# A chunked RWKV-7 recurrence with its short sequences packed four to a chunk, and the work that needs no state moved under the triangular inversion

**Profile.** One profiled execution on the slowest core, in us unless ns is written; L12 is line 12 of the kernel. 1 busy time (PEld: TensorE's weight loads), 2 busy tenths in 40 slices (PEclk: granted clock), 3 DMA queues, 4 the chain that ended last, 5 costly groups with the idle time before them and its releaser, 6 DMA issues. The chain is left out here.

```text
span 2499.8 us, 53899 instructions
## 1 busy us (share of the span) xinstructions
PE 2122.2 (85%) x23313; PEld 1441.6 (58%) x23313; DVE 618.8 (25%) x1304; ACT 366.5 (15%) x906; POOL 105.3 (4%) x182
## 2 busy tenths in 40 slices
PE   7979498888799998987642895799999999999975
PEld 4745355444477776664432784566686666667643
DVE  2023254343200001032357333221112111111103
ACT  2014132222100001111010110121111011001101
POOL 0000111221000000000100000000000000000001
PEclk9989699899899999977856666899999999999987
DMA  7247799999712313563001003197997879899795
GB/s 260 101 168 285 228 297 313 302 332 299 269 68 101 126 59 101 179 218 120 15 18 26 10 2 88 63 350 303 344 346 270 338 292 373 330 354 383 295 403 180
DMA packets 290386, 538.07 MB, mean 215 GB/s; under 512 B 33077, under 2 KB 83122, under 8 KB 290156
## 3 DMA queue, kind: packets, MB, share of 16 engines
q1 hardware_dynamic: 276982, 493.14, 56.2%
q0 software_dynamic: 12960, 41.43, 4.8%
q10 hardware_dynamic: 214, 0.13, 0.0%
HBM read 520.82 MB, written 13.83 MB: 214 GB/s over the span
## 5 line engine op out<-in xcount | busy, mean ns | idle before, releaser
L2179 PE MATMUL PS<-moe_ring,moe_X 128*32 128x256 f32 (+1 forms) x5376 | 293.2, 368 | 26.3 <-DMA moe_ring<-in_moe_w 19.8
L415 PE MATMUL PS<-H,w_ring 128*128 128x320 f32 (+1 forms) x1008 | 282.8, 444 | 31.1 <-DMA w_ring<-in_w_in_odd 17.6
L2199 PE MATMUL PS<-moe_ring,moe_HT 128*32 128x256 f32 x4224 | 261.6, 381 | 1.6 <-DVE moe_Y L2434 1.3
L415 PEld LDWEIGHTS PS<-H,w_ring 128*128 128x128 f32 (+1 forms) x1008 | 194.7, 194 | 115.7 <-DMA w_ring<-in_w_in_odd 17.9
L2179 PEld LDWEIGHTS PS<-moe_ring,moe_X 128*32 128x32 f32 x5376 | 179.9, 112 | 125.2 <-issue 22.2
L2179 PE MATMUL PS<-moe_ring,H 128*32 128x256 f32 (+1 forms) x3840 | 205.7, 361 | 3.6 <-issue 2.8
L1145 PE MATMUL PS<-H,ffn_ring 128*128 128x320 f32 x704 | 191.7, 436 | 3.5 <-ACT H L240 3.5
L2199 PEld LDWEIGHTS PS<-moe_ring,moe_HT 128*32 128x32 f32 x4224 | 143.9, 111 | 64.8 <-issue 5.1
L833 PE MATMUL PS<-ident,KV 128*128 128x128 f32 x832 | 123.3, 313 | 65.6 <-DVE KTT L917 20.4
L2179 PEld LDWEIGHTS PS<-moe_ring,H 128*32 128x32 f32 x3840 | 131.6, 110 | 66.2 <-issue 4.4
L1145 PEld LDWEIGHTS PS<-H,ffn_ring 128*128 128x128 f32 x704 | 134.8, 192 | 60.1 <-issue 4.9
(11 more groups left out here) (451 smaller groups left out, 2098.9 us busy)
## 6 DMA issues: line engine op xcount, KB each, us to landing
moe_ring<-in_moe_w SPq DMA_DIRECT2D x168, 1024.0 KB, 10.4
moe_ring<-in_moe_w SPq DMA_DIRECT2D x40, 2048.0 KB, 15.5
ada_ring<-in_ada_w SPq DMA_DIRECT2D x24, 2048.0 KB, 14.8
KV<-in_cache_win_kv SPq DMA_DIRECT2D x128, 256.0 KB, 8.3
KV<-in_cache_moba_kv POOLq DMA_DIRECT2D x128, 256.0 KB, 6.5
KV<-in_cache_moba_kv SPq DMA_DIRECT2D x128, 256.0 KB, 8.7
ffn_ring<-in_ffn_w SPq DMA_DIRECT2D x14, 2048.0 KB, 13.1
moe_ring<-in_moe_w SPq DMA_DIRECT2D x32, 512.0 KB, 8.5
```

Source lines behind the costliest of these rows:

```text
L415: last = pe.matmul(PS[0:width, banks[g % B], 0:TOK], RING[:, n % R, k, m:m + width], rhs[:, k, :], start=(k == 0), stop=(k == KT - 1))
L2179: mm = pe.matmul(PS[32 * j:32 * j + 32, i % 2, 0:2 * w].rearrange("p (a n) -> p a n", a=2), X[:, k, UNIT * u:UNIT * (u + 1)], RING[:, slot ...
L2199: mm = pe.matmul(PS[32 * g:32 * g + 32, 3, 0:256], HT[:, i % 2, 32 * j:32 * j + 32], rows[:, 256 * g:256 * (g + 1)], start=(j == 0), stop= ...
```

**Old kernel.**

| | us |
|---|---|
| median of three runs (lowest, highest) | 2518.68 (2517.49, 2525.24) |
| the profiled execution's own time | 2501.28 |
| its span | 2499.8 |
| TensorE matmuls busy | 2122.2 (85%) |
| VectorE busy | 618.8 (25%) |
| ScalarE busy | 366.5 (15%) |
| GpSimd busy | 105.3 (4%) |

**Reference program.**

```python
def rwkv7_scan(r, w, k, v, kk, a, s0):
    def step(s, inp):
        r_t, w_t, k_t, v_t, kk_t, a_t = inp
        sa = jnp.einsum('bhvk,bhk->bhv', s, -kk_t)
        s = (s * w_t[:, :, None, :] + sa[..., None] * (kk_t * a_t)[:, :, None, :]
             + v_t[..., None] * k_t[:, :, None, :])
        return s, jnp.einsum('bhvk,bhk->bhv', s, r_t)
```

**Modification.** The 64 sample tokens become two chunks of four samples each, so there are 10 chunks and 80 systems instead of 16 and 128; a second mask keeps tokens of different samples apart. The padding and the clearing of the padded buffers go. Products that need no state (keys with queries, transposes of keys and values, the masked values product, and the samples' start states) are done for all chunks before the steps, while VectorE inverts; the copies out of PSUM for these are ScalarE's, and the masks VectorE's ahead of the inversion. The 8 steps now carry only the prompt's chunk; the samples' remaining products are put into the gaps of steps 0 to 6, 16 products at a time in two places per step. A sample's own update takes only its 8 rows of the keys, by a copy with a row mask. The samples' states are turned and stored during steps 5 and 6. In the cut below, lines that go and stand in the functions above are left out.

```diff
 CH = 32
-NCH = SEQ // CH + NB
...
-                gp.memset(AR[:], 0.0).then_inc(zeroed, 1)
-                gp.memset(BK[:], 0.0).then_inc(zeroed, 1)
-                gp.memset(VS[:], 0.0).then_inc(zeroed, 1)
...
-                dve.wait_ge(zeroed, 4)
+                dve.wait_ge(zeroed, 1)
...
-                dve.tensor_copy(prompt_slots(VS, None), prompt_of(v))
-                dve.tensor_copy(sample_slots(VS, None), samples_of(v))
-                    dve.tensor_tensor(prompt_slots(buf, which), prompt_of(x), prompt_of(y), ALU.mult)
-                    dve.tensor_tensor(sample_slots(buf, which), samples_of(x), samples_of(y), ALU.mult)
+                    dve.tensor_tensor(buf[:, :, :, which, :], chunks_of(x), chunks_of(y), ALU.mult)
...
+        NQ, NPC, PACKS, STEPS = NCH * NH, SEQ // CH, NS // CH, SEQ // CH
+        EACH = CH // DT
+        UB, WB_ = (SCR[0:NQ, a].rearrange("q (s t) -> q s t", t=CH) for a in range(2))
+        TB = SCR[0:NQ, 2]
+        BKM = SCR[0:64].rearrange("p a n -> p (a n)").rearrange("p (b n) -> p b n", n=512)
+        SN = SO[:, 1:]
+        GE, BKN, VV = sb("GE", [64, NCH, NH, 64]), sb("BKN", [64, NCH, 512]), sb("VV", [64, NCH, 512])
+        ARS = sb("ARS", [P, 4, NB, CH])
...
+                sp.dma_start(GM[:], io["chunk_mask"]).then_inc(masks_in, 16)
+                sp.dma_start(ROWS[:], io["sample_rows"]).then_inc(masks_in, 16)
...
+                sp.wait_ge(so_out, 4)
+                sp.dma_start(io["rwkv_sample"].rearrange("b (i g) v k -> (g v) b i k", g=2), SO[:, 1:]).then_inc(stored, 16)
                 sp.wait_ge(so_out, 5)
...
+            @block.gpsimd
+            def _(gp):
+                gp.memset(ARS[:], 0.0).then_inc(ars_zero, 1)
+                gp.wait_ge(ars_zero, 1)
+                for j in range(EACH):
+                    own = slice(DT * j, DT * j + DT)
+                    gp.tensor_copy(ARS[:, :, j::EACH, own], AR[:, :, NPC:NCH, 0, own]).then_inc(ars_set, 1)
...
             @block.tensor
             def _(pe):
-                pe.wait_ge(loaded, 16 * NB + 16)
...
+                for pair in range(NCH // 2):
+                    if pair == 1:
+                        pe.wait_ge(m_out, 6)
+                    if pair >= 2:
+                        pe.wait_ge(g_out, 2 * (pair - 1))
+                    for c in range(2 * pair, 2 * pair + 2):
+                        for h in range(NH):
+                            at = (c % 2) * 256 + h // 2 * 64
+                            mm = pe.matmul(PS[0:64, (6, 4)[pair % 2] + h % 2, at:at + 64], BK[lo(h), h // 2, c].rearrange("p a t -> p (a t)"),
+                                           AR[lo(h), h // 2, c].rearrange("p a t -> p (a t)"), start=True, stop=True)
+                    mm.then_inc(g_done, 1)
...
+                pe.wait_ge(st_set, 4)
+                for c in range(NCH + 1):
+                    if c < NCH:
+                        if c >= 2:
+                            pe.wait_ge(bkn_out, c - 1)
+                            pe.wait_ge(vv_out, c - 1)
+                        for i in range(4):
+                            mm = pe.transpose(PS[0:64, c % 2, i * P:(i + 1) * P], BK[:, i, c].rearrange("p a t -> p (a t)"), ident[:])
+                        mm.then_inc(bkn_done, 1)
+                        for i in range(4):
+                            mm = pe.matmul(PS[CH:2 * CH, 2 + c % 2, i * P:(i + 1) * P], VS[:, i, CH * c:CH * (c + 1)], ident[:], start=True, stop=True)
+                        mm.then_inc(vv_done, 1)
+                    if c:
+                        a = c - 1
+                        if a == 0:
+                            pe.wait_ge(g_out, NCH)
+                        if a >= 2:
+                            pe.wait_ge(r0_out, a - 1)
+                        pe.wait_ge(vv_out, a + 1)
+                        for h in range(NH):
+                            mm = pe.matmul(PS[0:CH, 4 + a % 2, h * 64:(h + 1) * 64], GE[CH:2 * CH, a, h, 0:CH], VV[CH:2 * CH, a, h * 64:(h + 1) * 64],
+                                           start=True, stop=True)
+                        mm.then_inc(r0_done, 1)
+                pe.wait_ge(ars_set, EACH)
+                for p in range(PACKS):
                     for h in range(NH):
+                        at = p * 256 + h // 2 * HD
+                        for j in range(EACH):
+                            b = EACH * p + j
+                            mm = pe.matmul(PS[0:CH, 6 + h % 2, at:at + HD], ARS[lo(h), h // 2, b, :], ST[lo(h), 1 + b, h // 2, :],
+                                           start=(j == 0), stop=(j == EACH - 1))
+                mm.then_inc(sb2_done, 1)
+                def solve(c, bank):
                     for h in range(NH):
+                        mm = pe.matmul(PS[0:CH, bank, h * 64:(h + 1) * 64], UU[:, c * NH + h, :], VV[0:CH, c, h * 64:(h + 1) * 64], start=True, stop=True)
+                    return mm
+                def sample_y1(first):
...
+                            mm = pe.matmul(PS[lo(h), 6, at:at + DT], ST[lo(h), 1 + b, h // 2, :], AR[lo(h), h // 2, NPC + b // EACH, 1, own], start=True, stop=True)
+                    return mm
+                def sample_y2():
...
+                            mm = pe.matmul(PS[lo(h), 7, at:at + CH], VV[:, NPC + p, h * 64:(h + 1) * 64], GE[:, NPC + p, h, CH:2 * CH], start=True, stop=True)
+                    return mm
+                def sample_update(n):
...
+                            mm = pe.matmul(PS[lo(h), 6 + n % 2, at:at + HD], BKM[:, b, h * 64:(h + 1) * 64], VV[:, NPC + b // EACH, h * 64:(h + 1) * 64],
+                                           start=True, stop=True)
+                    return mm
+                def sample_states(n):
...
+                            mm = pe.matmul(PS[lo(h), 6 + n % 2, at:at + HD], ST[lo(h), 1 + b, h // 2, :], ident[lo(h), lo(h)], start=True, stop=True)
+                    return mm
+                def samples_first(s):
+                    if s == 0:
+                        pe.wait_ge(sb2_out, 4)
+                        for p in range(PACKS):
+                            solve(NPC + p, 6 + p).then_inc(sc_done, 1)
+                    if s == 1:
+                        sample_y1(2)
+                    if s == 2:
+                        sample_y1(6).then_inc(sy1_done, 1)
+                    if s == 3:
+                        pe.wait_ge(sy1_out, 1)
+                        pe.wait_ge(bkm_set, NB)
+                        sample_update(0).then_inc(supd_done, 1)
...
+                    if s == 6:
+                        pe.wait_ge(so_out, 1)
+                        sample_states(2).then_inc(so_turned, 1)
+                def samples_second(s):
+                    if s == 0:
+                        pe.wait_ge(su_set, 2)
+                        sample_y1(0)
+                    if s == 1:
+                        sample_y1(4)
+                    if s == 2:
+                        sample_y2().then_inc(sy2_done, 1)
...
+                    if s == 6:
+                        pe.wait_ge(so_out, 2)
+                        sample_states(3).then_inc(so_turned, 1)
+                pe.wait_ge(st_zero, 1)
+                pe.wait_ge(bkn_out, NCH)
+                pe.wait_ge(vv_out, NCH)
+                pe.wait_ge(r0_out, NCH)
+                for s in range(STEPS):
+                    if s:
+                        pe.wait_ge(st_done, s)
                     for h in range(NH):
+                        mm = pe.matmul(PS[0:CH, h % 2, h // 2 * 64:(h // 2 + 1) * 64], AR[lo(h), h // 2, s, 0, :], ST[lo(h), 0, h // 2, :], start=True, stop=True)
+                    mm.then_inc(b2_done, 1)
+                    if s:
+                        pe.wait_ge(y1_out, s)
+                    for h in range(NH):
+                        mm = pe.matmul(PS[lo(h), 4, h // 2 * CH:(h // 2 + 1) * CH], ST[lo(h), 0, h // 2, :], AR[lo(h), h // 2, s, 1, :], start=True, stop=True)
+                    mm.then_inc(y1_done, 1)
+                    if s == 0:
                         pe.wait_ge(moved, 64)
+                    pe.wait_ge(rh_set, 2 * (s + 1))
+                    solve(s, 2).then_inc(c_done, 1)
+                    samples_first(s)
+                    pe.wait_ge(u_set, s + 1)
                     for h in range(NH):
+                        mm = pe.matmul(PS[lo(h), 3, h // 2 * HD:(h // 2 + 1) * HD], BKN[:, s, h * 64:(h + 1) * 64], VV[:, s, h * 64:(h + 1) * 64],
+                                       start=True, stop=True)
+                    mm.then_inc(updated, 1)
+                    if s:
+                        pe.wait_ge(y2_out, s)
                     for h in range(NH):
+                        mm = pe.matmul(PS[lo(h), 5, h // 2 * CH:(h // 2 + 1) * CH], VV[:, s, h * 64:(h + 1) * 64], GE[:, s, h, CH:2 * CH], start=True, stop=True)
+                    mm.then_inc(y2_done, 1)
+                    samples_second(s)
+                pe.wait_ge(st_done, STEPS)
+                pe.wait_ge(so_out, 3)
+                for h in range(NH):
```

(174 more changed lines are left out.)

145 lines of the change are left out of this document (24 added, 121 removed).

**Predicted.** TensorE was taken to set the pace of the eight steps. Savings of 64 (steps), 16 (ahead), 8 (behind) and 2 us (preparation) sum to 90 us, hence 2429 us, 8 in 10 between 2410 and 2450.

**Outcome.** Faster: a run takes 4.3% less time than it did.

The changed kernel takes 2408.38 us (median of four runs, 2402.96 to 2416.66) against 2518.93 us before: a ratio of 0.9565, 95% interval 0.9544 to 0.9586, or 110.5 us less. The forecast was 2429 us with a range from 2410 to 2450.

The account below looks back on a forecast made before the run.

Parts of the forecast that it names:

- That TensorE sets the pace of the steps: Eight steps: TensorE busy 131.8 of 139.3 us, so time saved there should move the end by as much.
- What the steps would cost: Eight steps: 144 instructions each for seven, at 71 ns; estimated 75 us in all, so about 64 us go.
- What the samples cost in the steps: Steps 0 to 6: samples add 64 instructions to the prompt's 80, at 71 ns each; 10.2 us per step.
- Ahead of the steps: Before the inversion: first products need no load and are fewer, so it begins near 1315 instead of 1331, 16 us less.
- The inversion did stay: Inversion ahead of the steps: its 40.2 us stay, since fewer systems only leave partitions empty.
- That the moved work fits under the inversion: During the inversion TensorE and ScalarE idle; 30 copies of about 0.6 us and some 260 products fit there.
- Behind the steps: After the steps: 19.1 us lose most of 6.4 us of turning and 2.8 us of copies, about 8 us.
- In the preparation: Preparation stage: loses the clearing and some copies, perhaps 2 us.
- The way to the other side: Sample products delay the prompt's, steps stay 17.4 us, state-free work outlasts the inversion by 25 us: about 2530 us.

**Why the prediction had the right direction and too small a size.**

The forecast was 2429 us, 90 us less than before; measured were 2408.4 us, 110.5 us less. The main cause of the 110.5 us is that the products that need no state no longer stand in the eight steps, which fell from 139.3 to 63.8 us. Put back into the steps for six of the eight prompt chunks, with all else as changed, they lengthen the steps by 30.7 us and the whole from 2408.4 to 2437.7 us. The order inside a step is a smaller part: put back alone it costs 7.7 us in the steps; both together cost 41.6 us.

**That TensorE sets the pace of the steps.** Right. In the changed kernel it is busy 62.4 of the steps' 63.8 us. With the samples' products taken out of the steps, a step fell from 9.0 to 6.7 us at the same clock of 0.50, of which 0.9 us is waiting. That time saved there moves the end by as much held for the whole change, but not for every part of the old steps: with their sample chunks left out, which is half of their matmul instructions, they got only 15.1 us shorter.

**What the steps would cost.** This is the step of the sum that was mis-sized: 75 us were forecast and 63.8 measured, so the steps gave 75.5 us and not 64. The count was nearly right (1056 matmul instructions recorded, 1088 counted; two groups of step 0, 32 instructions, run before the inverse arrives). The price was wrong: 71 ns each was the mean over the old steps, and the work that was moved out was the dear part of them. In the old steps the state-free work was these four groups: turns of values, keys with queries, masked values, turns of keys (busy us, mean ns of one, idle before):

```profile
L1643 PE MATMUL PS<-ident,VS 128*32 128x128 f32 x112 | 19.9, 338 | 0.0
L1638 PE MATMUL PS<-AR,BK 64*64 64x64 f32 x224 | 15.2, 291 | 0.0
L1652 PE MATMUL PS<-VV,GE 32*32 32x64 f32 x224 | 15.1, 216 | 3.9 <-DVE VV L1734 3.9
L1641 PE MATMUL PS<-ident,BK 128*64 128x128 f32 x56 | 12.5, 366 | 0.0
```

They make 62.7 us for 616 instructions, 102 ns each. What is left of the 139.3 us is 76.6 us for 1250 instructions, 61 ns each, waits included (an estimate, since the groups overlap a little at their edges). The changed steps show 60 ns (63.8 us over 1056). So the mean of a mixture priced the part that stayed.

**What the samples cost in the steps.** The forecast counted the samples' 64 instructions per step at full price and named no gain of its own for packing; the runs show that packing gave little there. In the kernel before, leaving the eight padded sample chunks out of the steps took only 15.1 us off their 139.3 us: the two chunks had filled each other's waits, and with one of them gone TensorE waited 39 us instead of 6. In the changed kernel the packed samples cost 12.6 us in the steps (63.8 against 51.2 us with the samples behind them). The prompt alone went from 124.2 to 51.2 us, and these 73.0 us are nearly the whole gain of 75.5. (In both pairs the clock of the steps was higher with the samples, 0.67 against 0.53 and 0.58 against 0.50, so the samples' own cost is understated; by how much, no run shows.)

Where the prompt's 73.0 us went can be read from the same two traces, both with the samples out of the steps and with middle steps at a clock of 0.50. An old step took 17.1 us and a new one 6.7 us. Of the difference of 10.4 us, 7.95 us are the state-free products, with a wait of 2.15 us for VectorE's masks and copies of them; 1.46 us are the wait for VectorE's adds, and 1.0 us is less waiting at the start of a step. What is left, TensorE's work that reads the state and its products, is 5.8 us in both. Over the seven steps that had the state-free work (step 0's stood ahead of them already) the first part is 53.8 of the 73.0 us.

**Ahead of the steps**, 16 us were forecast and 21.7 measured. By the forecast's own terms, products that start 7.4 us earlier and take 5.2 us less with the same trip behind them, the inversion would begin 12.5 us earlier; the 16 us were a slip. The start came as those terms say: the systems go out 8.8 us into the phase and not 21.8, 13.0 us less. The trip through HBM itself stayed: its two transfers took 5.5 and 3.1 us before, and 4.2 and 4.8 us after. But from its start to the inversion it is 9.1 us and not 16.2, and this wait the forecast had missed: before, the data had landed more than 7 us before VectorE, held up by copies, the first step's masks and a clearing, began to invert; now this work comes earlier or is ScalarE's. The way back is 7.0 us and not 8.6. The inversion did stay: 40.2 and 40.3 us.

**That the moved work fits under the inversion.** Right: TensorE's and ScalarE's last work before the steps ends at about 1357 us and the inversion at 1364 us, so it is not on the path.

**Behind the steps** 10.7 us went, 8 forecast: beside the turning and the copies, the larger store, of the samples' states, now leaves 0.8 us into the last step, so that the next phase begins 3.0 us after the last store was issued and not 7.5. **In the preparation** 2 us were forecast and nothing came (70.8 and 70.6 us): the clearing ran on GpSimd beside VectorE, and though VectorE's busy time fell from 51.4 to 48.6 us, the stage did not get shorter.

**The way to the other side**, steps that stay at 17.4 us behind the sample products and state-free work that outlasts the inversion by 25 us, for 2530 us in all, did not come: no step took more than 9.2 us, of which the samples are about 2.4 us, and the state-free work ended 7 us before the inversion. (With the gains that the forecast expected elsewhere, 16, 8 and 2 us, that way would have added up to about 2518 us.)

The sum measured in the phase, 107.9 us, fits the medians' 110.5 us; the difference is below what the unchanged stages vary from one execution to the next (the phase began 13 us apart in the two profiles). Not put back by any run is what remains between the steps with both parts undone (105.4 us) and those of the kernel before (139.3 us): chunk 1, whose work was left under the inversion in that run, the sample chunks' own state-free products, and VectorE's copies that ScalarE now makes.

**What to carry to other kernels.**

In a recurrence over chunks, sort each chunk's work by whether it needs the state, and put what doesn't where the engine idles; here 40 us of an inversion on VectorE took it for nothing. Price what stays by its own instructions and not by the mean of the stage, for the mean belongs to the mixture that is being taken apart. Filling one chain's waits with another is worth as much as there are waits: count them with one chain alone, 39 us in the old steps and 6.7 us in the new, and expect it to stop paying once the first chain has few left.

**What the runs showed of the hardware.**

TensorE's granted clock stayed at half, and fell to half, under unbroken work. In the changed kernel TensorE begins the steps at 0.50, 1.2 GHz, after 14.0 us of waiting, and steps 1 to 4 run at 0.50 while it is busy all of their 9.0 to 9.2 us with products of 32 or 64 rows; step 6, with as many instructions, runs at 1.00, 2.4 GHz, and takes 5.4 us. With 52 extra 128x128 matmuls in the 12.3 us ahead of the steps the clock was 1.00 there, 0.91 in the first 4.0 us of the steps and 0.50 in the next 9.0 us, with no gap in TensorE's work once the steps had begun. In both runs it rose again where the turning of the samples' states joins the steps. The Trainium skill, "TensorE: Matmul & The Clock Gate", Part 1, names two levels of the clock, has them follow how busy TensorE has been, and has activity release the throttle. This trace agrees as to the two levels, but here 9.0 us busy of 9.0 us went with the lower one; which property of the products decides was not tried. The moved work did not simply hold the clock up either: back in the steps for six chunks, it went with 0.62 to 0.64 in steps 2 to 5, against 0.50 to 0.56 without it, but with 0.77 and 0.85 in steps 6 and 7, against 1.00 and 0.89; and in the kernel before without its sample chunks the middle steps, which contain it, run at 0.50. What the move gave or lost through the clock is therefore not separated.
